# Stick-breaking attention: the product of sigmoid and running product moves from VectorE to GpSimd, with a second buffer, and the ring of value pages shrinks from 12 to 10 places

### What does this kernel compute?

```python
def sb_block(q, k, v, q_pos, k_pos, bias):
    """Stick-breaking weights for one query block: A[t,s] = beta_ts * prod_{s<j<t}(1-beta_tj)."""
    z = einsum('bqhd,bkhd->bhqk', q, k) * (SB_HD ** -0.5) + bias[None, :, None, None]
    mask = k_pos[None, :] < q_pos[:, None]
    log_1m = where(mask, log_sigmoid(-z), 0.0)
    after = cumsum(log_1m, axis=3, reverse=True) - log_1m
    att = where(mask, exp(log_sigmoid(z) + after), 0.0)
    return einsum('bhqk,bkhd->bqhd', att, v)
```

### What was edited?

GpSimd, which had no work in the stage, gets a queue of its own with the 128 products of beta and running product; VectorE no longer has `weigh`. `unbroken` (`rest` in the code) gets a buffer for even and one for odd steps, so VectorE's next 1 - beta waits for the products of two steps before, no longer of the step before. The ring of value pages has 10 places instead of 12.

```diff
-VR = 12
+VR = 10
...
-        rest = sb("unbroken", [P, 2, T + 1])
+        rest = sb("unbroken", [P, 2, 2, T + 1])
...
+            @block.gpsimd
+            def _(pool):
+                for n in range(ND):
+                    W = P * (DUOS[n][1] + 1)
+                    for h in two:
+                        pool.wait_ge(s.scanned[h], n + 1)
+                        pool.tensor_tensor(beta[:, n % 2, h, 0:W], beta[:, n % 2, h, 0:W], rest[:, n % 2, h, T - W + 1:T + 1], ALU.mult).then_inc(s.att[h], 1)
...
                     for h in two:
                         dve.wait_ge(s.z_read[h], Z_BASE[n + 1])
-                        if n:
-                            dve.wait_ge(s.att[h], n)
-                        dve.tensor_scalar(rest[:, h, T - W:T], beta[:, n % 2, h, 0:W], -1.0, 1.0, ALU.mult, ALU.add).then_inc(s.broken[h], 1)
+                        if n >= 2:
+                            dve.wait_ge(s.att[h], n - 1)
+                        dve.tensor_scalar(rest[:, n % 2, h, T - W:T], beta[:, n % 2, h, 0:W], -1.0, 1.0, ALU.mult, ALU.add).then_inc(s.broken[h], 1)
                     for h in two:
                         dve.wait_ge(s.broken[h], n + 1)
-                        back = rest[:, h, T - W:T][:, ::-1]
+                        back = rest[:, n % 2, h, T - W:T][:, ::-1]
                         dve.tensor_tensor_scan(back, back, g.ones[:, 0:1].to_broadcast([P, W]), 1.0, ALU.mult, ALU.mult).then_inc(s.scanned[h], 1)
-
-                def weigh(n):
-                    W = P * (DUOS[n][1] + 1)
-                    for h in two:
-                        dve.wait_ge(s.scanned[h], n + 1)
-                        dve.tensor_tensor(beta[:, n % 2, h, 0:W], beta[:, n % 2, h, 0:W], rest[:, h, T - W + 1:T + 1], ALU.mult).then_inc(s.att[h], 1)
...
-                    if 0 <= step + 1 < ND:
-                        weigh(step + 1)
```

### What did one profiled run look like?

How to read it: one execution, slowest core, us unless ns; L and a number is a source line. 1 busy time by engine, 2 the same in 40 slices (tenths; PEclk the granted TensorE clock), 3 DMA queues, 4 the chain that set the end, 5 groups by cost and what they waited for, 6 DMA issues and landing times. The chain is left out here.

```text
span 4220.5 us, 65582 instructions
## 1 busy us (share of the span) xinstructions
PE 3659.1 (87%) x27496; PEld 3039.1 (72%) x27496; DVE 1798.4 (43%) x1979; ACT 1024.3 (24%) x1494; POOL 1127.3 (27%) x641
## 2 busy tenths in 40 slices
PE   7991776778788799999999996889987889999998
PEld 6981665568656388888868993444486579999998
DVE  2009655452351377777761015666623531111112
ACT  2113222211230211111112114555512321111111
POOL 2215221111110177778752100000011122222221
PEclk9995877889898799999999998989998999999999
DMA  3100000002315677777752126767623111111111
GB/s 121 48 26 8 7 5 7 8 5 81 125 42 208 236 235 248 245 237 243 243 185 64 43 64 258 278 257 286 260 81 131 39 40 46 46 51 46 46 50 62
DMA packets 323645, 496.75 MB, mean 118 GB/s; under 512 B 24206, under 2 KB 219035, under 8 KB 322840
## 3 DMA queue, kind: packets, MB, share of 16 engines
q1 hardware_dynamic: 208256, 423.22, 28.3%
q10 hardware_dynamic: 115096, 69.29, 5.5%
HBM read 465.80 MB, written 26.68 MB: 117 GB/s over the span
## 5 line engine op out<-in xcount | busy, mean ns | idle before, releaser
L574 POOL TENSOR_TENSOR w_lo<-w_raw,w_hi 128x1024 fp32r<-128x1024 f32 (+1 forms) x136 | 317.1, 2333 | 900.3 <-ACT w_hi L619 896.6
L426 POOL TENSOR_TENSOR w_lo<-w_raw,w_hi 128x1024 fp32r<-128x1024 f32 (+1 forms) x78 | 168.3, 2161 | 1350.1 <-ACT w_hi L404 1350.1
L725 PE MATMUL ps<-h_ffn_hi,w_hi 128*128 128x344 f32 (+1 forms) x1760 | 444.1, 350 | 8.1 <-POOL h_ffn_lo L311 5.7
L725 PE MATMUL ps<-h_ffn_lo,w_hi 128*128 128x344 f32 (+1 forms) x1760 | 442.6, 349 | 0.0
L725 PE MATMUL ps<-h_ffn_hi,w_lo 128*128 128x344 f32 (+1 forms) x1760 | 441.0, 348 | 0.0
L619 ACT ACTIVATE w_hi<-w_raw 128x1024 fp32r<-128x1024 f32 (+1 forms) x136 | 140.7, 1036 | 1202.2 <-PE ps L725 1201.6
L613 POOL TENSOR_TENSOR k_ring<-k_ring,query_rows 128x1024 f32<-128x1024 f32 x160 | 398.6, 2516 | 5.1 <-DMA k_ring<-in_cache_sb_k 5.1
L663 DVE TENSOR_REDUCE cache_logits<-k_ring 128x16 f32<-128x1024 f32 x256 | 307.9, 1220 | 134.8 <-POOL k_ring L613 131.5
L725 PEld LDWEIGHTS ps<-h_ffn_hi,w_hi 128*128 128x128 f32 x1760 | 310.1, 189 | 44.1 <-issue 12.7
L725 PEld LDWEIGHTS ps<-h_ffn_lo,w_hi 128*128 128x128 f32 x1760 | 312.2, 189 | 27.7
L725 PEld LDWEIGHTS ps<-h_ffn_hi,w_lo 128*128 128x128 f32 x1760 | 309.3, 188 | 27.8
(11 more groups left out here) (510 smaller groups left out, 6733.3 us busy)
## 6 DMA issues: line engine op xcount, KB each, us to landing
k_ring<-in_cache_sb_k SPq DMA_DIRECT2D x256, 512.0 KB, 4.4
v_ring<-in_cache_sb_v SPq DMA_DIRECT2D x256, 512.0 KB, 6.4
w_raw<-in_w_ffn_gate ACTq DMA_DIRECT2D x44, 512.0 KB, 5.7
w_raw<-in_w_ffn_up ACTq DMA_DIRECT2D x44, 512.0 KB, 5.3
w_raw<-in_w_ffn_down ACTq DMA_DIRECT2D x40, 512.0 KB, 4.5
w_raw<-in_w_in_ab SPq DMA_DIRECT2D x22, 512.0 KB, 3.9
ahead_w<-in_w_ffn_gate SPq DMA_DIRECT2D x5, 2048.0 KB, 19.8
ahead_w<-in_w_ffn_up SPq DMA_DIRECT2D x5, 2048.0 KB, 19.8
```

The costliest lines, as they stand in the source:

```text
L426: pool.tensor_tensor(W[m % 2].lo[:, :, :], raw[m % 2][:, :, :], W[m % 2].hi[:, :, :].bitcast(F32), ALU.subtract).then_inc(s.w_low, 1)
L574: eng.tensor_tensor(block_of(W[j % 2].lo, j), block_of(raw[j % 2], j), block_of(W[j % 2].hi, j).bitcast(F32), ALU.subtract).then_inc(s.w_l ...
L725: last = pe.matmul(ps[:, (q % slots) * nb + n, 0:w], wp, xp[:, n * w:(n + 1) * w], start=k == 0 and a == 0, stop=k == kt - 1 and a == 2)
```

### How long did it take before?

| what | value |
|---|---|
| median time of 3 runs | 4,228.66 us |
| span of the profiled execution | 4,220.5 us |
| busy over the span: TensorE, VectorE, ScalarE, GpSimd | 3,659.1, 1,798.4, 1,024.3, 1,127.3 us |
| attention stage, from the first scan to the last turning | 2,557.7 to 3,065.8 us |
| busy in 2,840 to 2,940 us: TensorE, VectorE, ScalarE, GpSimd | 87.54, 65.46, 51.25, 0.00 us |
| granted TensorE clock and DMA share there | 0.92 and 0.85, 323 GB/s |
| product on VectorE (`weigh`), count and start times | 128, 2,562.1 to 3,064.8 us |

### What was predicted before the run?

TensorE, busy some 87% of a middle stretch, was taken to bound the attention stage. 4,228.7 - 16 (half its waits for VectorE) + 4 (wide tiles) gave about 4,216, put at 4,215 us, range 4,188 to 4,244.

### What happened to the run time?

The edit cost 0.64% of the run time.

The changed kernel takes 4,252.60 us (median of 4 runs, 4,243.21 to 4,255.48) against 4,226.52 us before in the same comparison: 1.0064 times as long, 95% interval 1.0043 to 1.0085, some 26 us slower. The profiled execution took 4,252.8 us.

The account below looks back on a forecast made before the run.

Parts of the forecast that it names:

- the relief I counted on: Attention stage: taking the multiplication off VectorE, 1.21 us per head at the widest, shortens TensorE's waits by 16 us.
- VectorE goes to its other work up to 2.4 us earlier: Behind the wide tiles' scans: VectorE reaches cached sums, column copy and next narrow tile up to 2.4 us earlier.
- TensorE's 32.6 us of waits for VectorE: Attention stage: 15.5 us for weights, 13.4 us for cached softplus, 3.7 us for a late bank; half taken as won.
- the first product runs under the second scan: Widest query tile: GpSimd's first product overlaps the second head's scan, leaving a scan and two products, 7.3 us.
- nearly even: Widest tile's weights: first head 1 us earlier, second 0.35 us later; about 4 us given back over a dozen wide tiles.
- The rival: GpSimd and VectorE slow each other on SBUF, 0.8 us on each of 32 wide tiles, about 4,250 us; slower 0.21.
- The ring and the second buffer: Value pages' ring of 10 places is never waited for, as before; the second buffer lets VectorE run ahead.

Follow-up runs that it names:

- the one run that was to check the sum: Changed kernel with narrow tiles' 1 - beta replaced by ones and six cached-sum operations by copies, both through one-input reductions; 4,234.31 us, 1.0026 of before.

### Why was the prediction wrong?

It forecast 4,215 us, some 14 us less than the 4,228.7 us measured until then; the kernel became 26 us slower, 4,252.6 us against 4,226.5 us in the same comparison.

**The main cause.** GpSimd's products hold up VectorE. Two kinds of VectorE's operations are held (they have been started and stand still) while GpSimd's product of two tensors runs: those that read two tensors in SBUF, and the fast ones with one input, such as 1 - beta, which takes 691 ns for 1,024 keys where the product took 1,210 ns. In the changed kernel the 1 - beta of 256 keys took 1,221 ns instead of 288, the maximum of the softplus 1,753 instead of 665. With the product left out on every engine the kernel took 0.9942 of the time before; with the same 128 products on GpSimd on a tile that nobody waits for, it took 1.0012. The holds alone are therefore worth 0.0070, about 29 us, as much as the whole loss of 0.0064. Some 18 us of such holds lie in the cached samples' sums: with these replaced by operations that aren't held, a variant of the changed kernel went from 4,252.67 to 4,234.31 us.

The 29 us reach the time through TensorE: with GpSimd's products aside it was idle in the attention stage for 19.2 us more than without any product, and busy for 11.5 us more with the same matmuls, at a mean granted clock of 0.91 of full speed instead of 0.95. The prediction had no term for the clock.

The Trainium skill ("SBUF — State Buffer", Who interferes with whom) says that VectorE and GpSimd share a pair of ports as an exclusive lock for a whole instruction, that a VectorE operation in a two-port mode or with two SBUF inputs needs it, and that the later one "fully blocks". By that rule the relief I counted on is no relief, and the trace agrees: VectorE's narrow 1 - beta began on time and ended with GpSimd's product, 3.57 us for two heads instead of 0.49.

**The step that failed: "VectorE goes to its other work up to 2.4 us earlier".** The prediction took half of TensorE's 32.6 us of waits for VectorE as won, 16 us. It went by the free places in VectorE's queue, and gave the operations in them the durations they had while GpSimd was at rest. VectorE was rid of 89.8 us of products, and its busy time fell by 7.3 us. TensorE's waits for the weights, the softplus and the late bank grew from 32.6 to 51.6 us.

**The second step that failed: "the first product runs under the second scan".** By it I had the weights of the widest tile nearly even: the first head's 1 us earlier, the second head's 0.35 us later (7.3 against 6.96 us). The first product hardly runs there: it took 3.89 us, and 2.16 us when GpSimd was made to wait for both scans. So at 1,024 keys, on the mean of eight tiles, the first head's product ended 1.8 us after the second scan instead of 1.3, and the second head's 4.0 us instead of 2.4: 0.5 and 1.6 us later than with VectorE's products. TensorE waited 26.3 us for the weights, where it had waited 15.5. This came about although GpSimd was quicker than the 2.52 us that I took from another stage (2.13 us for 1,024 keys, second head).

In time, lateness cost 0.0052 (the changed kernel less the one with its products aside), about 22 us, and the product on VectorE had cost 0.0058, about 24 us, which fell away; that these two nearly cancel, as "nearly even" had it, is luck. That the parts add up like this is an assumption of the subtraction. No run has the lateness without any hold, VectorE is held a little less in the kernel with its products aside (by 71 us in the narrow 1 - beta and the cached sums, 80 us in the changed kernel), and the one run that was to check the sum came out at 1.0026 where it gives 0.9994.

**The rival had the right time and the wrong place.** I named mutual slowing of GpSimd and VectorE as the way to about 4,250 us, at 0.8 us in each of 32 wide tiles, and gave slower a chance of 0.21. The mechanism was the true one. Its price doesn't lie in the wide tiles' own operations on VectorE (the scan of 1,024 keys took 2,274 ns, as before) but in what VectorE does behind them, the cached sums with some 18 us of it. The 0.8 us came from no row, so that its 26 us are those measured is luck.

**The ring and the second buffer.** That the smaller ring costs nothing was judged rightly, as far as the runs tell: TensorE waits for no value page, and with the product alone put back on VectorE the kernel took 0.9999 of the time before (0.9989 to 1.0008). The second buffer, which was to let VectorE run ahead, brought nothing there.

**What stays open** is the share of the narrow tiles. Freed from the hold in 1 - beta, they were held in the scan right behind it (1,342 ns for 256 keys instead of 669), and the time didn't move (1.0072, and 1.0064 as changed). Open too is what the lateness of the weights costs without any hold.

### What carries over to other kernels?

Before work is moved from VectorE to GpSimd, list what VectorE will do in the meantime: here what read two SBUF tensors, and the fast operations with one input such as 1 - beta, waited for GpSimd, and GpSimd waited for the scans. Beside GpSimd's products only the reductions with one input (414 to 416 ns for 256 keys) and the small copies out of PSUM (171 ns, 170 before) were seen to keep their time. A price for a GpSimd operation is good only with the neighbour it was measured beside: the same product of 1,024 keys took 2.16 or 3.89 us. A dummy of the moved work on a tile that nobody waits for is a cheap way to measure the price of company apart from that of lateness.

### What did the runs show of the hardware?

A scan whose second input is a single column spread over the row behaves like an operation with two SBUF inputs: it kept GpSimd's product of 1,024 keys at 3.89 instead of 2.16 us, and was itself kept by a product, 1,342 instead of 669 ns for 256 keys. A reduction with one SBUF input was not held: 686 ns for 512 elements beside GpSimd's products, where the addition with two inputs in its place took 1,656 ns.

The recorded span of a held instruction begins when it is started and contains the time it stands still; no wait is listed for it. In the list of waits it can't be found, only in the mean duration of a form that had no reason to change. The narrow 1 - beta of two heads, for one, stood at 3.57 us instead of 0.49 us.

The mean granted clock of the attention stage went with TensorE's idle time in it and not with GpSimd's work: 0.95 with 52.1 us idle and GpSimd at rest, 0.92 with 68.8 us and GpSimd at rest, 0.91 with 71.4 us and GpSimd busy for 215.8 us, 0.89 with 88.3 us and GpSimd busy for 231.4 us.
